# Last two pairs of adaptive-modulation quanta: channel sums on GpSimd in place of TensorE, two of them in later slots

## The diff under test

For pairs 6 and 7 GpSimd multiplies each of the 8 channel tiles (both quanta of the pair at once, 128 x 512) by the first condition, in place, and adds the eight tiles in three rounds (4, 2 and 1 additions). TensorE then adds the 128 rows with four matmuls whose stationary operand is ones, 64 columns wide; ScalarE copies 256 columns (not 512); TensorE transposes two pieces (not four); VectorE makes one addition with the bias. Only the latent condition is computed for these two pairs. The pairs sit in slots 21 and 23 in place of 18 and 20; the loads are issued where they were. Cut to its core:

```diff
-ADA_SLOTS = list(range(6, 21, 2))
+ADA_SLOTS = list(range(6, 17, 2)) + [21, 23]
+POOL_PAIRS = (6, 7)
+ADA_LOAD = {8 + 2 * j: j for j in range(8)}
...
+        pair_rows = cond32[:].rearrange("p k m -> p (k m)")
+        def pair_part(j, k):
+            return ada_raw[:, 2 * (j % 2):2 * (j % 2) + 2, k, :]
...
-                if r - 2 in ADA_OF_SLOT:
-                    for n in ada_pair(ADA_OF_SLOT[r - 2]):
+                if r in ADA_LOAD:
+                    for n in ada_pair(ADA_LOAD[r]):
                         load_ada(n)
...
+            pool.wait_ge(cond_set, 1)
+            for j in POOL_PAIRS:
+                for k in range(KT):
+                    if k % 4 == 0:
+                        for n in ada_pair(j):
+                            pool.wait_ge(ada_in[k // 4][n % NADA_RAW], 16 * (n // NADA_RAW + 1))
+                    step(nc.gpsimd.tensor_scalar(pair_part(j, k), pair_part(j, k), cond[:, k, 0:1], 0.5, ALU.mult, ALU.mult))
+                for n in (4, 2, 1):
+                    pool.wait_ge(pool_step, steps[0])
+                    for k in range(n):
+                        last = nc.gpsimd.tensor_tensor(pair_part(j, k), pair_part(j, k), pair_part(j, n + k), ALU.add)
+                        if n > 1:
+                            step(last)
+                last.then_inc(pair_summed, 1)
             pool.wait_ge(tr_done, TB)
...
-                nc.scalar.activation(tanh[:, 1, :], bank(g), ACT.Copy).then_inc(freed["act"], 1)
+                if j in POOL_PAIRS:
+                    nc.scalar.activation(pair_rows, bank(g)[:, 0:2 * P], ACT.Copy).then_inc(freed["act"], 1)
+                else:
+                    nc.scalar.activation(tanh[:, 1, :], bank(g), ACT.Copy).then_inc(freed["act"], 1)
...
-                ada_terms(bank(g), q // 12, 2 * (q % 12), 4).then_inc(freed["dve"], 1)
+                if j in POOL_PAIRS:
+                    pair_terms(bank(g), q // 12, 2 * (q % 12)).then_inc(freed["dve"], 1)
+                else:
+                    ada_terms(bank(g), q // 12, 2 * (q % 12), 4).then_inc(freed["dve"], 1)
+
+            def pair_terms(turned, layer, m0):
+                col = V_ADAB + NADA * layer + m0
+                parts = turned[:, 0:2 * P].rearrange("p (e h q) -> p h e q", e=2, h=2)[:, :, :, 0]
+                return nc.vector.tensor_tensor(mod[:, layer, m0:m0 + 4, 0].rearrange("p (h e) -> p h e", h=2), parts,
+                                        vec[:, col:col + 4].rearrange("p (h e) -> p h e", h=2), ALU.add)
...
                 group_bank_free(pe, g, None)
+                if j in POOL_PAIRS:
+                    pe.wait_ge(pair_summed, j - POOL_PAIRS[0] + 1)
+                    for e in range(2):
+                        for half in range(2):
+                            last = nc.tensor.matmul(bank(g)[64 * half:64 * half + 64, P * e:P * e + P], ones[:, 0:64],
+                                                    ada_raw[:, 2 * (j % 2) + half, 0, P * e:P * e + P], start=True, stop=True)
+                    last.then_inc(proj_done, 1)
+                    return
...
-                for e in range(4):
-                    last = nc.tensor.transpose(bank(g)[:, P * e:P * e + P], tanh[:, 1, P * e:P * e + P], ident)
+                rows = pair_rows if j in POOL_PAIRS else tanh[:, 1, :]
+                for e in range(2 if j in POOL_PAIRS else 4):
+                    last = nc.tensor.transpose(bank(g)[:, P * e:P * e + P], rows[:, P * e:P * e + P], ident)
                 last.then_inc(proj_done, 1)
```

More of the change, by code:

```diff
@@ L544, in build_program @@
         ada_summed, ada_copied, ada_turned, ada_set = sem("ada_summed"), sem("ada_copied"), sem("ada_turned"), sem("ada_set")
+        pair_summed, pool_step = sem("pair_summed"), sem("pool_step")
         amod_set = sem("amod_set")
@@ L813, in _, with step @@
             pool.memset(eps_ln[:], LN_EPS).then_inc(eps_set, 1)
+            steps = [0]
+            def step(ins):
+                steps[0] += 1
+                ins.then_inc(pool_step, 1)
+            pool.wait_ge(cond_set, 1)
[12 more added lines that the diff above has]
+                last.then_inc(pair_summed, 1)
             pool.wait_ge(tr_done, TB)
@@ L1654, in _ @@
                         ada_pair_finish(ADA_OF_SLOT[s - 1])
-                    if L0_CHUNKS[s - 1][0] != "bz":
+                    if L0_CHUNKS[s - 1][0] not in ("bz",):
                         l0_evacuate(s - 1)
```

## What the kernel has to compute

```python
def adaln_terms(cond, w_ada, b_ada):
    m = jax.nn.silu(cond) @ w_ada + b_ada        # cond: c or c_ctx, w_ada: 1024 x 3072
    return jnp.split(m, 3, axis=-1)              # shift, scale, gate

for li in range(DEPTH):                          # DEPTH = 2
    need_ctx = li < DEPTH - 1
    shift_l, scale_l, gate_l = adaln_terms(c, ada_w[li], ada_b[li])
    shift_c, scale_c, gate_c = adaln_terms(c_ctx, ada_w[li], ada_b[li])
    xl = rms_norm(h_lat, norm_w[li]) * (1.0 + scale_l[:, None, :]) + shift_l[:, None, :]
    ...
    h_lat = h_lat + gate_l[:, None, :] * out_l
    if need_ctx:
        h_ctx = h_ctx + gate_c * out_c
```

## Baseline

| what | value |
|---|---|
| median of three runs | 1055.14 us |
| time of the profiled execution (its span) | 1052.2 us |
| PE busy | 1032.1 us (98%) |
| DVE busy | 733.7 us (70%) |
| ACT busy | 591.1 us (56%) |
| POOL busy | 2.6 us, 10 instructions |
| chain that ended last, by engine | PE 90%, DVE 6%, ACT 2%, issue 1% |
| granted TensorE clock in 40 slices | 9 tenths or more in all of them |

### Its profile

The page is one execution under the profiler, slowest core; times in us unless marked ns, Lnnn a source line. Parts: engine busy times, 40 slices in busy tenths (PEclk is TensorE's granted clock), DMA queues, the critical chain, the costliest instruction groups (busy, mean ns, idle before and its releaser), DMA issues.

```text
span 1052.2 us, 17814 instructions
## 1 busy us (share of the span) xinstructions
PE 1032.1 (98%) x6745; PEld 879.4 (84%) x6745; DVE 733.7 (70%) x1569; ACT 591.1 (56%) x1188; POOL 2.6 (0%) x10
## 2 busy tenths in 40 slices
PE   6999999999999999999999999999999999999997
PEld 3677777788986779989898988889989898888886
DVE  4635576786687657797689775658797688665565
ACT  4534245553365556567667664446578767655444
POOL 0000000000000000000000000000000000000000
PEclk9999999999999999999999999999999999999999
DMA  9998661223333225565555556666455456555662
GB/s 328 274 345 264 183 197 41 81 61 100 100 101 91 61 61 151 137 179 141 141 141 160 160 161 193 188 188 182 132 160 161 128 147 166 155 168 179 184 218 81
DMA packets 203693, 165.38 MB, mean 157 GB/s; under 512 B 7117, under 2 KB 172729, under 8 KB 203609
## 3 DMA queue, kind: packets, MB, share of 16 engines
q1 hardware_dynamic: 203088, 163.28, 53.0%
q0 software_dynamic: 192, 0.66, 0.2%
q10 hardware_dynamic: 328, 0.32, 0.1%
HBM read 163.18 MB, written 1.05 MB: 156 GB/s over the span
## 4 chain that ended last, share of the span: by engine, by line
PE 90%; DVE 6%; ACT 2%; issue 1%; DMA 0%; ACTq 0%; DVEq 0%
PE pj L2088 24%; PE pj L2090 23%; PE pj L2089 23%; DVE w_lo L1341 2%; PE tr L2657 1%; PE pj L2183 1%; PE ac L2450 1%; PE tr L2316 1%; PE ac L2593 1%; PE sc L2436 1%; PE sc L2304 1%; PE ac L2330 1%; ACT w_hi L839 1%; PE sc L2439 1%; PE ac L2596 0%
## 5 line engine op out<-in xcount | busy, mean ns | idle before, releaser
L1341 DVE TENSOR_TENSOR w_lo<-raw,w_hi 128x1024 fp32r<-128x1024 f32 (+2 forms) x258 | 309.4, 1202 | 154.5 <-ACT w_hi L839 153.4
L839 ACT ACTIVATE w_hi<-raw 128x1024 fp32r<-128x1024 f32 (+2 forms) x258 | 267.6, 1040 | 97.4 <-PE pj L2090 90.2
L2088 PE MATMUL pj<-h_hi,w_hi 128*128 128x256 f32 (+1 forms) x960 | 297.1, 309 | 0.5 <-DVE m_lo L1747 0.2
L2090 PE MATMUL pj<-h_hi,w_lo 128*128 128x256 f32 (+1 forms) x960 | 290.5, 303 | 0.0
L2089 PE MATMUL pj<-h_lo,w_hi 128*128 128x256 f32 (+1 forms) x960 | 290.3, 302 | 0.0
L2088 PEld LDWEIGHTS pj<-h_hi,w_hi 128*128 128x128 f32 x960 | 183.2, 191 | 16.5 <-issue 8.4
L2090 PEld LDWEIGHTS pj<-h_hi,w_lo 128*128 128x128 f32 x960 | 183.2, 191 | 7.2
L2089 PEld LDWEIGHTS pj<-h_lo,w_hi 128*128 128x128 f32 x960 | 183.4, 191 | 6.3
L2088 PE MATMUL pj<-w_hi,h_hi 128*128 128x512 f32 x344 | 137.3, 399 | 0.4 <-DVE h_lo L1415 0.4
L2090 PE MATMUL pj<-w_hi,h_lo 128*128 128x512 f32 x344 | 134.2, 390 | 0.0
L2089 PE MATMUL pj<-w_lo,h_hi 128*128 128x512 f32 x344 | 134.2, 390 | 0.0
(11 more groups left out here) (376 smaller groups left out, 1479.6 us busy)
## 6 DMA issues: line engine op xcount, KB each, us to landing
raw<-in_w_in_dram SPq DMA_DIRECT2D x152, 512.0 KB, 3.8
ada_raw<-in_ada_w_dram SPq DMA_DIRECT2D x48, 512.0 KB, 8.4
raw<-in_even_w_in_dram SPq DMA_DIRECT2D x28, 512.0 KB, 7.0
raw<-in_w_branch_dram SPq DMA_DIRECT2D x24, 512.0 KB, 3.6
raw<-in_w_out_dram SPq DMA_DIRECT2D x16, 512.0 KB, 4.3
raw<-in_odd_w_in_dram SPq DMA_DIRECT2D x11, 512.0 KB, 4.0
raw<-in_even_w_out_dram SPq DMA_DIRECT2D x8, 512.0 KB, 3.8
raw<-in_odd_w_out_dram SPq DMA_DIRECT2D x8, 512.0 KB, 3.9
```

The source lines that it names most:

```text
L839: last = nc.scalar.activation(hi, src, ACT.Copy)
L1341: last = nc.vector.tensor_tensor(lo, src, hi.bitcast(F32), ALU.subtract)
L2088: nc.tensor.matmul(dst, lh, rh, start=first, stop=False)
L2090: return nc.tensor.matmul(dst, ll, rh, start=False, stop=final)
```

## Expected

TensorE was taken to bound the kernel; each pair saves 1.86 - 0.50 + 0.22 = 1.58 us, two 3.2 us, less a little friction: 1055.1 - 2.9 = 1052.2 us, 8 times in 10 between 1051.2 and 1054.8.

## Measured

The edit cost 0.64% of the run time.

The changed kernel takes 1061.81 us (median of five runs, 1060.69 to 1062.31) where the kernel before takes 1055.14 us on the same chip: a ratio of 1.0064, 95% interval 1.0053 to 1.0075. It is slower by 6.7 us. The profiled execution has a span of 1060.3 us and took 1062.31 us.

What follows compares the result with a forecast made beforehand.

Steps and rivals of the forecast that it cites:

- TensorE bounds the kernel there, and its saving comes off the end: Around slot 20: TensorE busy all of the time, so matmul time removed, 3.2 us for two pairs, shortens the kernel.
- GpSimd is in time: Before slots 21 and 23: thirty GpSimd operations near one microsecond each fit in some 50 us, so TensorE should not wait.
- A little for some friction: Whole kernel: a small allowance taken off the 3.2 us saving, leaving 2.9 us.
- the branch in which the two engines disturb each other: Before slot 21: SBUF conflict makes VectorE 1.7 times as long, TensorE waits some 6 us; about 1058.4 us; slower outcomes 0.10.
- an overlap of neighbours in different halves: The pair's four new matmuls: neighbours writing different column halves overlap in twos, taking 0.50 us instead of 0.99 us.

## Review

### Why the prediction was wrong

**The main cause.** GpSimd's 30 operations and VectorE hold each other up at SBUF. Leaving them out and keeping the rest of the change gave 1052.75 us (2.2 us under the kernel before), adding them to the old form 1060.31 us (5.4 us over), and the changed kernel took 1061.81 us: they cost it 8.9 us. With 64 GpSimd memsets in their place, 31 us of work in place of 35 but with no read, it took 1053.66 us.

**TensorE bounds the kernel there, and its saving comes off the end.** This step of the prediction was true of the kernel before, and not of the changed one. The size was good: 3.2 us forecast; 3.0 us by the durations and by the trace with GpSimd's work left out, 2.2 us by that run's median (the 0.8 us between them are open). The step left out that VectorE can take over. Busy 27.3 us of the 40 from 140 to 180 us before, VectorE was busy 37.3 us after, and TensorE idled nearly 4 us waiting for it.

**GpSimd is in time.** The prediction gave its 30 operations some 50 us, at about one microsecond each. True: the last sum ended at 172.6 us, and TensorE read the first one after 194. The operations took 1.2 us each on average: a product of 128 x 512 mostly 0.69 to 0.86 us, an addition 1.28 us at the least and up to 2.28 us when VectorE was in front.

**"A little for some friction".** This is the step that failed. Of the 3.2 us saved the prediction gave back 0.3 us for friction; the 30 operations cost 8.9 us. It had the branch in which the two engines disturb each other, at 1058.4 us, with 1 in 10 for any slower outcome. That branch is what happened, and even it was 3.4 us short: it had TensorE wait some 6 us (it idled nearly 4), kept the full saving and had no lower clock. The test was not whether GpSimd is in time but what VectorE does meanwhile: in those 35 us it has softmax products and sums whose operands are all in SBUF, on the loop that feeds TensorE its next scores and probabilities. From 137 to 175 us the means rose, at equal size, from 751 to 1276 and from 486 to 785 ns (4 and 2 scaled additions), from 487 to 984 and from 354 to 772 (4 and 2 products), from 425 to 1196 and from 426 to 829 (the last two steps of 3 rotations), and from 160 to 732 (5 single columns): some 12 us more for VectorE, in a stretch of 38 us where it had been busy for 26.9 and was busy for 35.0 now.

The Trainium skill states the mechanism ("SBUF — State Buffer", section "Who interferes with whom"): VectorE and GpSimd share one pair of SBUF ports, held for a whole instruction, so that the later one is blocked fully; an operation of VectorE with two SBUF inputs collides only with a GpSimd instruction that reads SBUF, and a product by a column in its two-port mode with both kinds. The runs agree on which operations collide: a reduction from PSUM took 684 ns (686 before); under memsets the two-input operations kept 424 and 600 ns while the product rose from 411 to 1025 ns. They agree less on who waits for how long: under memsets a product that had started at 143.16 us took 2.08 us, while three memsets that started after it ended before it.

**What was not foreseen: VectorE's delay costs more than itself.** Two costs come on top of the 4.8 us that the trace shows when the same operations run beside the old form. While VectorE sets the pace, time saved on TensorE turns into idle time (2.2 us of the 3.0, by the sum of what is left). And TensorE's clock fell: in both profiles of the changed kernel it stood at 0.50 of full speed, which is the 1.2 GHz level, from about 173 to 179 us. By the lag behind the kernel before, which grew in that stretch, it cost some 2.5 us.

TensorE was busy when the clock fell, at 172.5 to 173 us. Before that it had idled until 170.6 us, for 1.1 us in one profile and 2.0 us in the other, and had then been busy for two microseconds. So idle time went ahead of the fall, but it does not explain it alone: with the same GpSimd work beside the old form TensorE idled 3.3 us from 155 to 175 us (3.9 and 5.0 us in the changed kernel) and kept clock 1.00, even behind 172 to 174 us with only 1.01 us busy; and of the changed kernel's two profiles one had a dip from 159 to 163 us and the other, idle for a little longer before it, had none. No run changed the idle time alone, so what decides is open.

The Trainium skill says of the clock ("TensorE: Matmul & The Clock Gate", "Part 1: The HAM clock gate") that it falls to its lower level after the array has been idle. The rows here agree in that idle time stands before each fall. In these two profiles the idle stretch before a fall was 2.0 us at most, and TensorE was at work again when the clock fell.

### What to carry to other kernels

An idle GpSimd is not free: before moving elementwise work to it, look at what VectorE does in the same microseconds. If its operations there have two SBUF inputs, or are products of a whole SBUF tile by a column, each may wait for GpSimd (here 0.3 to 0.8 us each on average), whether or not it is heavy itself. The reductions that read PSUM kept their times. GpSimd work that only writes left the two-input operations alone, but held the products up by 0.6 us each, and cost the kernel 0.9 us. And a saving on the bounding engine counts only as long as it stays the bounding engine: sum the change's side effects on the runner-up, over its slack in that stretch.

### What the hardware showed beside

- The blocking shows as a longer duration and not as a wait, on either engine, and the start times do not always tell who goes first. At 143.62 us VectorE's 128 x 1024 subtraction started first and kept its time (1.23 us), and the GpSimd addition behind it took 2.28 instead of 1.28 us. But a GpSimd product that started at 156.83 us, 0.2 us before the next such subtraction, took 1.90 us while the subtraction kept 1.21 us. VectorE operations in a row can hold up a GpSimd one, and memsets in a row held up a VectorE product for 1.6 us.
- A lower clock cost nothing while TensorE waited anyway: in one profile of the changed kernel the clock was 0.91 and 0.74 from 155 to 165 us, in the other 1.00, and by 169 us both stood equally far behind (4.4 and 4.6 us).
- Four float32 matmuls of 64 x 128 in two column halves took 0.58 us from start to start, where four of 128 x 128 took 0.99 us: near the half that the prediction estimated from an overlap of neighbours in different halves.
- With only writes on GpSimd, the trace was 2.7 us ahead of the kernel before at 321 us (2.1 us with the start taken off) but only 1.1 us in span: 1.6 us went in a dip of TensorE's clock (0.83 from 420 to 430 us), long after GpSimd's work. What brought that one on is open.
